# State-space loads begun in the front stage, w_ada's later pieces over eight tiles, tables from tile 9

**Profile.** The page is one execution under the profiler, slowest core; times in us unless marked ns, Lnnn a source line. Parts: engine busy times, 40 slices in busy tenths (PEclk is TensorE's granted clock), DMA queues, the critical chain, the costliest instruction groups (busy, mean ns, idle before and its releaser), DMA issues.

```text
span 2861.5 us, 40232 instructions
## 1 busy us (share of the span) xinstructions
PE 2744.7 (96%) x15909; PEld 2222.1 (78%) x15909; DVE 1351.7 (47%) x2778; ACT 1000.1 (35%) x2063; POOL 427.8 (15%) x568
## 2 busy tenths in 40 slices
PE   6899998979999989999999999999999999999997
PEld 3668886767787768787888888888888888999975
DVE  5647884547667468785333223332233322333321
ACT  4112221327789456654222212222122221223210
POOL 1207795430001000000000010000110001100001
PEclk8999999989999999999999999999999999999999
DMA  7663333743423976556755436654356643544422
GB/s 287 209 197 109 133 111 125 280 148 115 154 84 124 395 281 198 186 173 211 223 165 158 157 123 189 193 162 162 123 171 190 177 166 125 170 148 148 133 89 77
DMA packets 326197, 484.21 MB, mean 169 GB/s; under 512 B 22537, under 2 KB 229641, under 8 KB 317290
## 3 DMA queue, kind: packets, MB, share of 16 engines
q1 hardware_dynamic: 306760, 355.63, 38.7%
q0 software_dynamic: 18928, 125.92, 12.6%
q10 hardware_dynamic: 322, 0.09, 0.0%
HBM read 392.28 MB, written 155.95 MB: 192 GB/s over the span
## 4 chain that ended last, share of the span: by engine, by line
PE 72%; ACT 2%; DMA 1%; DVE 1%; issue 1%; SPq 0%; POOL 0%; DVEq 0%; POOLq 0%; ACTq 0%
PE f_ps L2474 35%; PE f_ps L2494 17%; PE c_ps_w L1975 5%; PE a_o_ps L396 2%; PE a_s_ps L367 2%; PE a_t_ps L378 2%; PE c_ps_glu L1950 2%; PE b_ps_t L1615 1%; ACT a_probs L434 1%; PE a_o_ps L404 1%; PE b_ps_s L1627 1%; PE b_ps_o L1652 1%; PE a_t_ps L347 1%; PE b_ps_p L1637 1%; DMA a_v<-out_dram 1%
## 5 line engine op out<-in xcount | busy, mean ns | idle before, releaser
L2474 PE MATMUL f_ps<-f_h,f_ws 128*128 128x512 f32 (+1 forms) x5280 | 1005.8, 352 | 5.4 <-DMA f_h<-scratch_h2T 5.4
L2474 PEld LDWEIGHTS f_ps<-f_h,f_ws 128*128 128x128 f32 x5280 | 860.3, 188 | 149.9 <-DMA f_h<-scratch_h2T 8.5
L2568 DVE TENSOR_TENSOR f_ws<-raw,f_ws 128x1024 fp32r<-128x1024 f32 x264 | 316.7, 1228 | 381.1 <-ACT f_ws L2521 381.0
L2494 PE MATMUL f_ps<-f_ws,f_aT 128*128 128x512 f32 x2112 | 492.4, 394 | 0.5 <-DVE f_tmp L2578 0.5
L2494 PEld LDWEIGHTS f_ps<-f_ws,f_aT 128*128 128x128 f32 x2112 | 396.4, 188 | 99.7 <-issue 8.4
L2521 ACT ACTIVATE f_ws<-raw 128x1024 fp32r<-128x1024 f32 x264 | 268.2, 1049 | 382.7 <-PE f_ps L2494 374.9
L859 PE MATMUL p_out_ps<-p_w,p_hT 128*128 128x512 f32 x1632 | 385.7, 395 | 3.5 <-DVE p_hT L921 2.4
L859 PEld LDWEIGHTS p_out_ps<-p_w,p_hT 128*128 128x128 f32 x1632 | 305.4, 189 | 76.9 <-issue 11.6
L2591 DVE TENSOR_TENSOR f_tmp<-f_sl,f_ps 128x512 f32<-128x512 f32 (+1 forms) x110 | 64.6, 588 | 554.1 <-PE f_ps L2474 553.6
L2549 ACT ACTIVATE f_aT<-f_tmp 128x512 fp32r<-128x512 f32 (+1 forms) x110 | 60.3, 548 | 451.0 <-DVE f_tmp L2591 451.0
L434 ACT ACTIVATE a_probs<-a_probs,a_o 128x256 f32<-128x256 f32 (+1 forms) x384 | 171.1, 451 | 0.9 <-DVE a_o L475 0.8
(11 more groups left out here) (336 smaller groups left out, 2936.3 us busy)
## 6 DMA issues: line engine op xcount, KB each, us to landing
raw<-in_w_gate_dram SPq DMA_DIRECT2D x88, 512.0 KB, 4.1
raw<-in_w_up_dram SPq DMA_DIRECT2D x88, 512.0 KB, 5.2
raw<-in_w_down_dram SPq DMA_DIRECT2D x88, 512.0 KB, 4.2
out_dram<-in_cache_k_dram POOLq DMA_DIRECT2D x8, 4088.0 KB, 14.2
out_dram<-in_cache_v_dram POOLq DMA_DIRECT2D x8, 4088.0 KB, 14.3
p_ring<-in_w_ada_dram SPq DMA_DIRECT2D x32, 512.0 KB
b_k<-in_cache_k_dram SPq DMA_DIRECT2D x16, 1024.0 KB
b_v<-in_cache_v_dram SPq DMA_DIRECT2D x16, 1024.0 KB
```

Of the source, the lines that this page charges most:

```text
L2474: mm = pe.matmul(out, ws[p % SPLIT][:, a, k * 128:(k + 1) * 128], h2[:, y, k, c0:c1], start=(k == 0 and x == 0), stop=(k == KT - 1 and x = ...
L2494: mm = pe.matmul(ps[down_bank(b, h, j)][:, :], aT[:, a, k, at:at + 128], ws[p % SPLIT][:, y, (k % 2) * 512:(k % 2 + 1) * 512], start=(k == ...
L2568: dve.tensor_tensor(ws[p % SPLIT][:, 1], raw[:, p % RAW], ws[p % SPLIT][:, 0].bitcast(F32), ALU.subtract).then_inc(w_lo, 1)
```

**Starting point.**

- time, median of 3 runs: 2858.14 us (2857.72 to 2862.97)
- profiled execution, its own time: 2863.3 us
- its span: 2861.5 us
- mean granted TensorE clock: 0.981 of full speed
- TensorE busy: 2744.7 us (96%)
- VectorE, ScalarE, GpSimd busy: 1351.7, 1000.1, 427.8 us
- DMA: 484.21 MB, mean 169 GB/s

**Computes.**

```python
def decoder_layer(x, c, attend, h0, ...):
    shift1, scale1, gate1, shift2, scale2, gate2 = ada_modulation(c, w_ada, b_ada)   # silu(c) @ w_ada + b_ada
    h = rms_norm(x, norm1_g) * (1.0 + scale1) + shift1
    zcols = h @ w_in                                  # q | k | v | u, 512 columns each
    q, k = rms_norm(q, q_gain), rms_norm(k, k_gain)   # by head of 64
    o_att, k_keep, v_keep = attend(q, k, v)           # dilated windows (128,1), (512,4), (2048,16)
    y_ssm, h_last = s5_mixer(u, h0, ...)              # per group of 16 channels a complex state of 64
    merged = concat([rms_norm(o_att, attn_out_g), rms_norm(y_ssm, ssm_out_g)])
    x1 = x + gate1 * (merged @ w_out)
    h2 = rms_norm(x1, norm2_g) * (1.0 + scale2) + shift2
    ff = (silu(h2 @ w_gate) * (h2 @ w_up)) @ w_down
    return x1 + gate2 * ff, k_keep, v_keep, h_last

# s5_mixer: h_t = a_bar h_(t-1) + b_bar u_t (associative scan), y = Re(C h) + D u, y = gelu(y), y * sigmoid(y @ w_glu)
```

**Patch.**

- The 16 pairs of w_ada pieces that used to go four a tile over tiles 1 to 4 go two a tile over tiles 1 to 8; GpSimd's tables begin at tile 9 instead of tile 6.
- The first loads of the state-space stage (u of block 0, its input matrices, the first two groups' tables, the sample states and sample u) are issued in the front, into places of front tiles that are free by then; block 0 of u is regrouped there. The last tile makes u before v.
- The first three q and k tiles of attention are loaded during the state-space stage, whose end no longer waits for the stores of y and of the states; those waits move into attention.
- In the last half of the last feed-forward block the last two w_down pieces are taken tile by tile, the sums are made on VectorE and each tile is stored by itself.

Semaphores of the front and the state-space stage are now held to the end of both, and tiles of the state-space stage lie at fixed places.

```diff
@@ front_stage @@
-    TILE_PAIRS = 4
-    PAIRS0, PAIRS1 = 1, 5
-    POOL_FIRST = 6
+    TILE_PAIRS = 2
+    PAIRS0, PAIRS1 = 1, 9
+    POOL_FIRST = 9
...
+        u0 = M.at("y_u0", [128, HALF, LC, 128], homes["x"])
+        ug = keep["ug"] = [M.at("y_ug0", [128, HALF, GB, LC, CH], homes["hT"] + 8192), None]
+        uS = keep["uS"] = [M.at("y_uS0", [NB, GROUPS // 2, LC, CH], homes["A"]), None]
+        zw0 = keep["zw0"] = M.at("y_zw0", [128, 2 * GB * 128], homes["ring"])
+        t01 = keep["t01"] = M.at("y_t01", [128, 2, UG, NCH], homes["qk"])
+        hin = keep["hin"] = M.at("y_hin", [128, 2, 4, ST], homes["ab"])
...
@@ front_stage, sync: the loop now runs over 16 tiles, and this follows it @@
+            load_u0(1, slice(112, 128))
+            store_zc(UNITS - 1)
+            store_zw(UNITS - 1)
+            store_zm(UNITS - 2)
+            sp.wait_ge(d_zt, 16 * UNITS)
+            sp.wait_ge(d_zw, 16 * UNITS)
+            sp.dma_start(zw0[:, :], z[0][:, Z_W:Z_M]).then_inc(keep["w0_loaded"], 16)
+            for j, name in enumerate(("state_ssm_re", "state_ssm_im", "state_ssm_im", "state_ssm_re")):
+                sp.dma_start(hin[:, :, j, :], t[name].rearrange("b g n -> (b g) n").rearrange("(r p) n -> p r n", p=128)).then_inc(keep["hin_loaded"], 16)
+            sp.wait_ge(u_out, T)
+            sp.wait_ge(keep["us_zeroed"], 1)
+            for s in range(TS):
+                sp.dma_start(uS[0][:, :, TS + s, :], vu[s:NS:TS, AW:AW + SW // 2].rearrange("b (g c) -> b g c", c=CH)).then_inc(keep["uS0_moved"], 16)
+            sp.wait_ge(qk_gained, T)
+            sp.dma_start(t["q"][at(LAST), :], qk[0:NS, 0:AW]).then_inc(d_qk, 16)
+            sp.dma_start(t["k_new"], qk[0:NS, AW:2 * AW]).then_inc(d_qk, 16)
             sp.wait_ge(d_mst, 64 * 3)
...
+            sp.wait_ge(d_qk, 32 * T)
+            sp.dma_start(t01[:, :, :, :], z[0][:, Z_T:Z_COLS].rearrange("p (a g k) -> p a g k", a=2, g=GB)[:, :, 0:UG, :]).then_inc(keep["t01_loaded"], 16)
+            sp.wait_ge(v_out, T)
+            sp.dma_start(t["v_new"], vu[0:NS, 0:AW]).then_inc(d_v, 16)
@@ front_stage, scalar, last tile: u before v, the first block of u regrouped @@
+                    out_u(n)
+                    act.wait_ge(keep["u0_loaded"], 16 * (HALF + 1))
+                    for half in range(HALF):
+                        last = act.activation(ug[0][:, half].rearrange("p g s c -> p s g c"), u0[:, half].rearrange("p s (g c) -> p s g c", g=GB), ACT.Copy)
+                    last.then_inc(keep["grouped"], 1)
+                    out_v(n)
@@ front_stage, tensor @@
-            def between(n, c):
-                if PAIRS0 <= n < PAIRS1:
-                    pair((n - PAIRS0) * TILE_PAIRS + c)
...
+            def between(n, i):
+                if PAIRS0 <= n < PAIRS1 and i % 2:
+                    pair((n - PAIRS0) * TILE_PAIRS + i // 2)
...
-                for c in range(4):
+                for i, c in enumerate((0, 1, 3, 2) if n == LAST else range(4)):
@@ state_space_stage, sync @@
-            load_u(0)
-            for j, name in enumerate(("state_ssm_re", "state_ssm_im", "state_ssm_im", "state_ssm_re")):
-                sp.dma_start(hin[:, :, j, :], states(name)).then_inc(d_h, 16)
-            sp.dma_start(uS[:, :, :], us).then_inc(d_us, 16)
-            load_zc(0)
+            load_tables(T_FIRST, 2 * T_FIRST, d_t2)
+            sp.dma_start(zc[:, 0, Z_M:Z_T], t["zc"][0, :, Z_M:Z_T]).then_inc(d_m[0], 16)
+            load_tables(2 * T_FIRST, GB, d_t[0])
             load_u(1)
...
+                if b == BLKS - 2:
+                    for n in range(A_IN):
+                        at = slice(n * QB, (n + 1) * QB)
+                        sp.dma_start(const["a_q"][:, n], t["q"][at, :]).then_inc(const["q_loaded"][n], 16)
+                        sp.dma_start(const["a_k"][:, n], t["k_prompt"][at, :]).then_inc(const["k_loaded"][n], 16)
                 sp.wait_ge(ya, GB * (b + 1))
...
-            sp.wait_ge(tails, 2)
...
-            sp.wait_ge(d_y, 16 * (HALF * BLKS + 1))
-            sp.wait_ge(d_f, 64)
@@ attention: the waits for y move here; c_gain is loaded at step 18 instead of first @@
+        pool.wait_ge(const["y_stored"], Y_STORES)
         for n in range(STEPS):
...
@@ ffn_parts: the last half of the last block @@
+        sample_sum(FB - 1, 1)
+        for j in range(4):
+            for k in range(2 * BY_TILE, HC):
+                pe.wait_ge(w_lo, (FB - 1) * PIECES + UP_PIECES + HALF_PIECES + k // 2 + 1)
+                mm = down_product(FB - 1, 1, k, j)
+            mm.then_inc(down, 1)
...
+                        for j in LAST_ORDER:
+                            scaled(b, h, j)
+                            summed(b, h, j)
...
+            for j in LAST_ORDER:
+                sp.wait_ge(added, tile_at(FB - 1, 1, j) + 1)
...
+                    sp.dma_start(t["y_prompt"][at:at + 128, 512:D], yp[:, j, :]).then_inc(d_out, 16)
```

More of the change, by code:

```diff
@@ L46, with __init__ @@
 class Pool_:
-    def __init__(self, nc, ctx, suffix=""):
-        self.nc, self.ctx, self.suffix, self.nums = nc, ctx, suffix, []
-        ctx.callback(self.clear)
+    def __init__(self, nc, ctx, suffix="", owner=None):
+        self.nc, self.ctx, self.suffix, self.sems = nc, ctx, suffix, owner.ctx if owner else ctx
+        self.nums = owner.nums if owner else []
+        if not owner:
+            ctx.callback(self.clear)
     def sb(self, name, shape, dt=F32):
@@ L246, in attention_parts @@
     o = M.at("a_o", [128, ORING, OROW], M.last + 20480)
-    mask = M.at("a_mask", [128, len(DILATIONS), 2 * QB], M.last + 28928)
+    mask = [M.at(f"a_mask{i}", [128, 2 * QB], at) for i, at in enumerate((M.early + 43008, M.early + 44032, M.last + 28928))]
     with ExitStack() as banks:
@@ L253, in attention_parts @@
     mask_made = P.sem("a_mask")
-    q_loaded, k_loaded = ([P.sem(f"a_{a}l{x}") for x in range(IN)] for a in "qk")
+    q_loaded, k_loaded = const["q_loaded"], const["k_loaded"]
     o_stored = const["o_stored"]
@@ L285, in turned_out @@
         last.then_inc((out_dve, out_act)[by_act(u)], 1)
+    Y_STORES = 16 * (HALF * BLKS + 1)
     def pool_part(pool):
-        pool.memset(mask[:, :, :], 0.0).then_inc(mask_made, 1)
-        pool.wait_ge(mask_made, 1)
+        for view in mask:
+            pool.memset(view[:, :], 0.0).then_inc(mask_made, 1)
+        pool.wait_ge(mask_made, len(mask))
         for i, (_, d) in enumerate(DILATIONS):
             turns, run = WIDE // d, QB * d // WIDE
-            before, own = (mask[:, i, x * QB:(x + 1) * QB].rearrange("p (r m) -> p r m", r=turns) for x in range(2))
+            before, own = (mask[i][:, x * QB:(x + 1) * QB].rearrange("p (r m) -> p r m", r=turns) for x in range(2))
             pool.affine_select(out=before, in_=before, compare_op=ALU.is_ge, fill=NEG, base=0, pattern=[[1, turns], [turns, run]],
@@ L529, in front_stage @@
     OCT = 8
-    TILE_PAIRS = 4
-    PAIRS0, PAIRS1 = 1, 5
-    POOL_FIRST = 6
+    TILE_PAIRS = 2
+    PAIRS0, PAIRS1 = 1, 9
+    POOL_FIRST = 9
     FIRST_MADE = 6
     SUM = slice(0, 24 * GROUPS)
+    homes = keep["homes"] = {}
     def rows(n):
@@ L542, in front_stage @@
     with ExitStack() as ctx:
-        P = Pool_(nc, ctx)
+        P = Pool_(nc, ctx, owner=keep["owner"])
         with ExitStack() as under:
@@ L578, in front_stage @@
         psY = P.ps("p_psY", [128, 512])
+        M = const["memory"]
+        u0 = M.at("y_u0", [128, HALF, LC, 128], homes["x"])
[4 more added lines that the diff above has]
+        hin = keep["hin"] = M.at("y_hin", [128, 2, 4, ST], homes["ab"])
+        keep["vu"] = vu
+        for v in ("u0_loaded", "w0_loaded", "t01_loaded", "hin_loaded", "uS0_moved", "us_zeroed", "grouped"):
+            keep[v] = P.sem("y_" + v)
         sm = vu[:, SUM].rearrange("p (j g) -> p j g", g=GROUPS)
@@ L654, in _, with load_u0, store_zc, store_zw @@
             load_pair(0)
-            for n in range(T):
+            def load_u0(half, ks):
+                first, end = (half * NCH // HALF + ks.start) * LC, (half * NCH // HALF + ks.stop) * LC
+                if half == 0:
+                    sp.wait_ge(hTp, T)
+                sp.wait_ge(d_u, 16 * (end // 128))
+                sp.dma_start(u0[ks, half], t["u"][first:end, 0:128].rearrange("(k s) c -> k s c", s=LC)).then_inc(keep["u0_loaded"], 16)
+            def store_zc(u):
+                zb, g = zc_block(u)
+                sp.wait_ge(s_cm, 2 * u + 2)
+                sp.dma_start(zb[:, Z_C + g * 128:Z_C + (g + UG) * 128].rearrange("p (g x) -> p g x", g=UG),
+                             cm[:, :, 1:, :].rearrange("p g j c -> p g (j c)")).then_inc(d_zc, 16)
+                sp.dma_start(zb[:, Z_CJ + g * 128:Z_CJ + (g + UG) * 128], cmJ[:, :, :, :].rearrange("p g j c -> p (g j c)")).then_inc(d_zc, 16)
+            def store_zw(u):
+                zb, g = zc_block(u)
+                sp.wait_ge(s_wTo, u + 1)
```

(186 more changed lines are left out.)

180 lines of the change are left out of this document (96 added, 84 removed).

**After the run.** The kernel needs nearly the same time, 0.45% less.

The changed kernel took 2847.81 us (median of 5 runs, 2844.12 to 2849.87) against 2858.15 us (2857.72 to 2863.08): a ratio of 0.9955, 95% interval 0.9941 to 0.997. The profiled execution has a span of 2846.0 us, where the one of before has 2861.5.

The account below looks back on a forecast made before the run. The prediction took TensorE to bound the front and state-space stage, where the change acts, with two idle seams. Its terms, +17 - 12.5 - 6 = -1.5 us, gave a forecast of 2856 us, range 2844 to 2868.

Parts of the forecast that it names:

- GpSimd as the bound of the front: Front: GpSimd's tables, possibly starting only at tile 9 instead of 6, end near 512 us; late gains hold back TensorE.
- The start of the state-space stage: TensorE's first state-space transpose comes near 522 us instead of 505; first seam costs 17 us more, 8 us saved counted in.
- The terms named, 306, 190, 13 and 5 us: Front, GpSimd: tile 9's gain near 306, sixteen tables about 190, second powers about 13, an octet load estimated at 5.
- The ring waits: Front: of 9.7 us of waits for w_ada pieces, 8 go, as two pieces a tile leave loads half a tile.
- The start of attention: Attention's first q and k rows are already loaded, so its first transpose can follow the barrier: 12.5 of 14.3 us removed.
- The end: Last sums tile by tile on VectorE, piecewise stores: last store smaller, issued near 2846 instead of 2850; some 6 us saved.
- The sum: Whole kernel: +17 for the first seam, -12.5 for attention's start, -6 for the end, giving -1.5 us.
- a gain above 0.2%: Whole kernel: faster by over 0.2%, chance 0.36; within 0.2% also 0.36, slower 0.28.
- The way to a slower kernel: Tables keep 12.2 us each to the end, late gains stall every tile from 13 on: 2868 us; slower had chance 0.28.

**Why: which steps of the prediction held, and where its sum missed.**

The changed kernel took 0.9955 of the time of before (0.9941 to 0.997), 2848 us where 2856 were forecast, with a range of 2844 to 2868. The outcome is the balance of one loss and four gains. The loss: w_ada's pieces pass through a buffer of two slots, the ring, in which GpSimd then makes its tables; with the pieces spread to tile 8 the tables could begin only at tile 9, and GpSimd, busy with them until 501.6 us, held back the gains and with them the last tiles and the state-space stage, which cost 29 us. The early loads, the start of attention, the end and the ring waits gained 45 us against it. Each size is from a kernel in which only that part was undone or done, or from the traces, by the first transpose on TensorE, with which the state-space stage starts:

| part | us |
|---|---|
| stores of zeros earlier, or pieces spread: no ring waits (zeros alone moved in the kernel before: 0.9967) | -9 |
| state-space loads issued in the front (first transpose 496.0 us with only the zeros moved, 484.5 with the early loads and the old order of pieces) | -12 |
| tables only from tile 9 (pieces and tables put back alone: 0.9853, first transpose at 484.5 instead of 513.3 us) | +29 |
| attention's first q and k preloaded, waits for stores moved (put back alone: 1.0002) | -13 |
| the last half by tiles, sums on VectorE, stores on SyncE (put back alone: 0.9993) | -11 |

A size that is a difference of two ratios is uncertain by some 3 to 7 us, from the intervals of the two. The five sizes add to -16 us; the measured 0.45% of 2858 us is 12.9 us, with an interval of 8.6 to 16.9 (the medians differ by 10.3). The second row is the difference of two traces' first transposes and holds all else that changed ahead of that transpose.

- **GpSimd as the bound of the front: right in its effect.** The prediction said that tables begun at tile 9 end long after the products, hold back the gains and the stores of q and k, and so delay TensorE and the state-space stage. With four of six products of each table left out, the first state-space transpose came at 478.6 us instead of 513.3 and the kernel took 0.9836 of the time of before. The late gains also showed inside the front: SyncE's queue waited 24.9 and 14.8 us for two of them before it could store that q and k, and behind them TensorE had a wait of 9.2 us in tile 14 and one of 9.3 us in tile 15. Both of TensorE's waits were gone in that kernel. One part missed: the tables did not end long after the products, as these waits held the products back too. TensorE's last product of the front ended at 498.2 us and the last table's store was issued by 501.6. With the old order of pieces and tables put back it ended at 479.3; of the 28.9 us at the first transpose 18.9 lie inside the front and 10.0 behind it.
- **The start of the state-space stage, forecast 17 us late: mis-sized; it was 7.9 us late** (505.4 to 513.3 us). The tables were put to end near 512 us and ended at 501.6. (The terms named, 306, 190, 13 and 5 us, add to 514, and sixteen tables at 12.2 us are 195 and not 190.) Six us of that came ahead of them: tile 9's gain stood at 300.3 us, not 306. The rest was their pace: 12.2 us a table was read from six tables of before whose stretch held 4.5 us of waiting for VectorE, 0.75 us a table. From 307.6 to 501.6 us, less 18.6 us for the second set of powers from which tables are made (forecast: 13), the sixteen took 11.0 us each. From the last table's store to the first transpose, with the last gain, the stores of q and k and the first loads in between, it took 11.8 us (forecast: 10).
- **The ring waits, 8 us by the spread: mis-sized, and only half the reason.** These are TensorE's waits for w_ada's pieces in the front. GpSimd's gain product of tile 9 came 13.9 us earlier (314.2 to 300.3). The longest wait, 5.8 us, arose while GpSimd's stores of zeros and the load of the second pair of pieces were in flight together, with the DMA engines full for 10 us (share 1.01), and in the 10 us in which it ended the mean granted clock was 0.66, a mix of the two levels (1.2 and 2.4 GHz) behind that wait. Moving the zeros alone in the kernel before brought 10.1 us at tile 9. The prediction overlooked that the change moves them. With the zeros put back into the changed kernel there was still no ring wait, so the spread does the same; the two overlap.
- **The start of attention, -12.5 us by loading its first q and k early: right in size.** The stretch from the first state-space transpose to attention's first shrank from 126.2 us (start of attention put back alone) to 113.6, and the time by 13.4 us. The waits for stores that the change moved into attention were put back with the loads, so the loads' own share is not shown.
- **The end, -6 us: mis-sized; it was -10.9.** Counted from the feed-forward network's last sample product, the last store is issued after 20.6 us instead of 24.2, so the earlier issue gave 3.6 us, about what was forecast for it. The larger part was behind the issue: from the last store's issue to the end of the span it was 10.7 us with a store of 1024 KB and one of 64 KB behind it on GpSimd, and 3.6 us with one of 256 KB on SyncE. The last store landed 4.3 us after its issue before and 2.0 us after the change. Behind the landing the span went on for 6.4 and 1.6 us, in which the DMA engines moved nothing and no engine was busy; that holds 4.8 of the 7.1 us. Whether the size, the issuing engine or the number of transfers sets it was not taken apart.
- **The sum, -1.5 us: too small by 9 to 11 us**, from the start of the state-space stage (+17 for +7.9) and the end (-6 for -10.9), which erred the same way. These sizes add to more than the medians differ, as the two traced executions are 15.5 us apart. The measured time lies within the range by its width, near its fast end; a gain above 0.2% had been given no more chance than no change (0.36 each). The way to a slower kernel that the prediction named (2868 us, with tables at 12.2 us to the end and a stall in every tile from 13 on) did not come: the tables took 11.0 us each, and only tiles 14 and 15 had a wait of that kind.

What the loss means: with the order of pieces and tables of the kernel before and all else of the change, the kernel took 2816.6 us, 0.9853 (0.9835 to 0.9872). With the zeros moved, the spread of w_ada brought 4 us at tile 9 (its gain at 304.3 us without the spread and at 300.3 with it) and cost 29 us in all, as the ring is shared with the tables.

**What to carry to other kernels.**

Before a load is spread out in time, ask who needs its buffer next: here the ring was held some three tiles longer, and GpSimd's work in it, which began that much later, held back the last tiles. An engine that is 15% busy over the span can be the bound of one stage: count its work from the first moment at which it may start, with the waits between its own pieces, against the time left. And when a change has many parts, undo them one by one: this one hid a loss of 29 us under gains of 45.

**What the runs showed of the hardware.**

Beside GpSimd's products, one of VectorE's could take over three times as long. In the front after, one product of VectorE started at 470.05 us, when GpSimd waited for a store to land, and took 0.40 us; the same line and operands took 1.50 us three us later, while GpSimd was multiplying:

```profile
470.05 0.40 DVE L1000 TENSOR_TENSOR z_t<-z_pwR,z_bbA 128x256 f32<-128x256 f32 x1
...
470.33 1.38 POOL L1259 TENSOR_TENSOR p_ring<-z_ab 128x512 f32<-128x512 f32 x1 [0.73 <-DMA scratch_zc<-p_ring]
470.38 0.41 DVE L1000 TENSOR_TENSOR z_t<-z_pwR,z_bbJ 128x256 f32<-128x256 f32 x1
...
472.99 1.35 POOL L1261 TENSOR_TENSOR p_ring<-p_ring 128x512 f32<-128x512 f32 x1
473.11 1.50 DVE L1000 TENSOR_TENSOR z_t<-z_pwR,z_bbA 128x256 f32<-128x256 f32 x1
```

Not every one did: the product at 470.38 us took 0.41 us beside a GpSimd product that took 1.38. GpSimd's first two products of a table (128x512) took 1.04 to 2.03 us between 307 and 502 us. The Trainium skill, "SBUF — State Buffer", section "SBUF: two separate sides", says that of a VectorE instruction with two SBUF inputs and a GpSimd instruction that reads SBUF, the one that starts first gets a shared pair of ports for the whole instruction and the other waits. The slow row agrees with that in kind: it ended at 474.6 us, 0.3 us behind the GpSimd product that had started 0.1 us before it. With four of GpSimd's six products of each table left out, two of VectorE's forms on that line took 0.57 and 0.63 us on average between 307 and 460 us instead of 0.84 and 0.83, while another of its lines (L1083) took 2.9 us instead of 2.0; what the two engines cost each other in all is not shown.
